# Paged attention over a cache of keys and values: eight pages laid partition-major instead of one page per slot

## The chip, the cores and the metric

The kernel runs on one core of one Trainium2 chip. The metric is device time of one execution in microseconds (us); lower is better. The median of three runs of the kernel before is 3718.3 us (3716.69 to 3718.43).

## The reference, cut to what matters

One inference step of a hybrid decoder: a prompt of 2048 tokens and a sample group of 8 sequences with 8 new tokens each. The change touches one mixer of the sample group, stick-breaking attention with 6 heads of 64 over a paged cache of 4096 past keys per sequence (32 pages of 128 keys, picked by a page table):

```python
past_k = pool_k[page_table].reshape(Bd, P, H_C, HEAD_DIM)
past_v = pool_v[page_table].reshape(Bd, P, H_C, HEAD_DIM)
...
z = einsum('bthe,bshe->bhts', q, k) * scale + b_sb
log_stay = where(mask, log_sigmoid(-z), 0.0)
later = cumsum(log_stay, axis=3, reverse=True) - log_stay
a = where(mask, exp(log_sigmoid(z) + later), 0.0)
return einsum('bhts,bshe->bthe', a, v)
```

So each weight needs the sum of `log_stay` over all later keys of its sequence. Each page of keys is 128 x 384 floats, 196,608 bytes, and so is each page of values.

## The kernel before, in words

The program is a row of phases with a barrier between them. The phase of the change is `stick_sample_phase`. It runs `N` = 32 steps: for each of the 8 sequences, 4 groups (`q`) of `NP` = 8 pages, last pages first. `n` is the step, `s = n % 2` picks the double buffers, 48 columns (`C`) are 6 heads by 8 new tokens.

- **Loads.** `PagedCache.load` (L2080) issues 8 DMAs a group, one a page. SyncE's queue (SP) carries keys into `KP`, GpSimd's queue (POOL) carries values into `VP`. A page fills slot `r` of the tile on all 128 partitions: partition p holds key p of the page, 1536 bytes. There are four buffers of each. A key buffer is refilled when the transposes of step n-4 are done, a value buffer when the value products of step n-4 are done. Groups 0 to 2 of the first sequence are loaded by the phase before (`EARLY` = 3); the other 29 groups of keys and of values load in this phase. Two of three tiles have names of an earlier phase, `cw_K` and `cw_V`.
- **TensorE** in each step, in this order: `logits(n,0)`, `turn(n+1)` for two of six banks, `logits(n,1)`, `back(n,0)` (L2724), `turn` for two banks, `back(n,1)`, `cumulate(n-1)` (L2735, L2736), `turn` for the last two banks (L2705), `values(n-1)` (L2748). In every fourth step from the sixth on, `cumulate` first does `fold_out` (L2692).
- **VectorE** adds the bias (`biased`, L2584), clamps to 40 (L2642), adds the sums to the logits (`exponents(n-1)`, L2599, followed by `total`, L2591, where there was a fold), starts the running sums (L2646), takes log1p against the logit (L2650, `L`), and makes eight dependent adds (L2654) that leave in `SL` the sums over slots. Between these it copies transposed keys out of PSUM (L2577).
- **ScalarE** does `exp` (L2543) and `ln` (L2545) of the clamped logits, then `weights(n-1)` (L2526): the `exp` that makes `T`, which `values(n-1)` reads. It also copies keys and logits.

`cumulate` of before makes the sum over later keys in PSUM, for all eight slots at once, 384 columns: a triangle of -1 times `L` gives later keys on later partitions of the same page (the key itself too), and a matrix of -1 times `SL` gives all keys of the slots before.

Of the kernel before, what the change touches and what calls it, by code (L numbers as in the profile page):

```python
# [10 lines left out]
ALU = mybir.AluOpType  # L11
# [3 lines left out]
P = 128  # L15
# [67 lines left out]
def wait_apart(eng, sem, value, passed):  # L83


    eng.wait_ge(sem, value)
    eng.sem_inc(passed, 1)
# [1968 lines left out]
class PagedCache:  # L2056


    NP, NG, EARLY = 8, 4, 3
# [16 lines left out]

    def load(self, eng, dst, src, landed, pages, q):

        for r in range(self.NP):
            eng.dma_start(dst[q][:, r, :], src[bass.ds(pages[self.NP - 1 - r], 1), :, :].rearrange("a p c -> p (a c)")).then_inc(landed[q], 16)  # L2080


def window_masks():
# [281 lines left out]
def stick_sample_phase(nc, A, S, O, G):  # L2365
# [4 lines left out]
    NP, PAIRS, HT_ = G.NP, 3, 2 * DT  # L2370
    NG, C = PAGES // NP, PAIRS * HT_
    N, HW = DB * NG, 32
    BANKS = 3
    FROM_ACT = (0, 2, 4)
    with ExitStack() as ctx:
        m = Mem(nc, ctx, "sc")
# [11 lines left out]
        ZB = [m.sb(f"ZB{i}", [P, NP, C]) for i in range(2)]  # L2388
        E = m.sb("E", [P, NP, C])
        L = [m.sb(f"L{i}", [P, NP, C]) for i in range(2)]  # L2390
        SL = [m.sb(f"SL{i}", [P, NP + 1, C]) for i in range(2)]
        AR = m.sb("AR", [P, NP, C])
        T = [m.sb(f"T{i}", [P, NP, PAIRS, HW]) for i in range(2)]
        SI = m.sb("SI", [P, DB, C])
# [6 lines left out]
        ident = m.sb("ident", [P, P])  # L2401
        fold = m.sb("fold", [P, HW])
        ntri = m.sb("ntri", [P, P])
        nones = m.sb("nones", [P, P])
        KTP = [m.ps(f"KTP{i}", [P, 4, P]) for i in range(BANKS)]
        ZT = m.ps("ZT", [P, 4 * P])
        Z2 = [m.ps(f"Z2{i}", [P, 4 * P]) for i in range(2)]
        APB = m.ps("AP", [P, 512])
        YP = m.ps("YP", [P, NC])
        consts = m.sem("consts")  # L2410
# [18 lines left out]
        l_ok = m.sem("l_ok")  # L2429
        s_ok = m.sem("s_ok")  # L2430
        arg_ok = m.sem("arg_ok")
        ar_ok = m.sem("ar_ok")
        a_ok = m.sem("a_ok")
        av_ok = m.sem("av_ok")
# [13 lines left out]
                eng.wait_ge(kt_v, u + 1 - a)  # L2448

        AP_ = APB[:, 0:NP * C].rearrange("p (r c) -> p r c", c=C)  # L2450
        FIN = APB[:, NP * C:NP * C + C].rearrange("p (g c) -> p g c", g=PAIRS)

        def folded(n):
# [3 lines left out]
        @block.gpsimd  # L2457
        def _(pool):
            pool.memset(ident[:, :], 0.0)
            pool.memset(fold[:, :], 0.0)  # L2460
            pool.memset(maskn[:, :, :], 0.0)
            for t in (ntri, nones):
                ins = pool.memset(t[:, :], -1.0)
            ins.then_inc(consts, 1)
            pool.wait_ge(consts, 1)
            pool.affine_select(out=ident[:, :], in_=ident[:, :], compare_op=ALU.not_equal, fill=1.0, base=0,
                               pattern=[[-1, P]], channel_multiplier=1).then_inc(consts, 1)
            pool.affine_select(out=ntri[:, :], in_=ntri[:, :], compare_op=ALU.is_ge, fill=0.0, base=0,
                               pattern=[[-1, P]], channel_multiplier=1).then_inc(consts, 1)

            pool.wait_ge(consts, 3)
            new = maskn[:, :, :].rearrange("p b (h t) -> p b h t", h=2)
            pool.affine_select(out=new, in_=new, compare_op=ALU.is_ge, fill=NEG, base=0,
                               pattern=[[-DT, DB], [0, 2], [0, DT]], channel_multiplier=1).then_inc(consts, 1)
            pool.wait_ge(consts, 4)
            pool.affine_select(out=new, in_=new, compare_op=ALU.is_gt, fill=NEG, base=0,
                               pattern=[[DT, DB], [0, 2], [1, DT]], channel_multiplier=-1).then_inc(consts, 1)

            for c in range(P // HW):
                pool.wait_ge(consts, 5 + c)  # L2480
                pool.affine_select(out=fold[:, :], in_=fold[:, :], compare_op=ALU.not_equal, fill=1.0, base=-c * HW,
                                   pattern=[[-1, HW]], channel_multiplier=1).then_inc(consts, 1)

            for q in range(G.EARLY, NG):
                G.load(pool, VP, A["cache_sb_v"], v_in, G.pages_of(mybir.EngineType.Pool, 0, q), q)
            with pool.Fori(1, DB) as b:
                for q in range(NG):
                    pages = G.pages_of(mybir.EngineType.Pool, b, q)
                    wait_apart(pool, av_ok, b * NG + (q - NG + 1), passed_pool)
                    G.load(pool, VP, A["cache_sb_v"], v_in, pages, q)  # L2490
# [69 lines left out]
        def _(dve):  # L2560
            dve.memset(QD[:, :, :, :], 0.0).then_inc(qz_ok, 1)
            dve.memset(SI[:, :, :], 0.0)
            for s in range(2):
                ins = dve.memset(T[s][:, :, :, :], 0.0)
# [3 lines left out]
            for h in range(2):  # L2568
                half = slice(h * HD, (h + 1) * HD)
                ins = dve.tensor_scalar(QD[half, :, :, h * DT:(h + 1) * DT].rearrange("p b g t -> p g b t"),  # L2570
                                        QL[half, :, :].rearrange("p g (b t) -> p g b t", t=DT), SCALE, None, ALU.mult)
# [23 lines left out]
            def exponents(n):  # L2595
                dve.wait_ge(arg_ok, n + 1)
                if n:
                    dve.wait_ge(a_ok, n)
                ins = dve.tensor_tensor(AR[:, :, :], ZB[n % 2][:, :, :], AP_[:, :, :], ALU.add)  # L2599
                if folded(n) is not None:  # L2600
                    ins = total(folded(n))
                ins.then_inc(ar_ok, 1)
# [12 lines left out]
            dve.wait_ge(zp_ok, 1)  # L2615
            dve.tensor_tensor(ZN[0][:, :, :], AP_[0:NS, :, :], BB[0:NS, :, :], ALU.add).then_inc(zn_ok, 1)
            dve.wait_ge(zn_ok, 1)
            dve.wait_ge(consts, 5)
            for g in range(PAIRS):
                ins = dve.tensor_tensor(ZN[1][:, :, g * HT_:(g + 1) * HT_], ZN[0][:, :, g * HT_:(g + 1) * HT_], maskn[:, :, :], ALU.add)  # L2620
            ins.then_inc(zn_ok, 1)
# [8 lines left out]
            for n in range(N):  # L2630
                s, (b, q) = n % 2, divmod(n, NG)
                if n + 1 < N:
                    keys(n + 1, 1)
                if n == 1:
                    dve.wait_ge(np_ok, 1)
                    for g in range(PAIRS):
                        ins = dve.tensor_copy(YN[:, :, g, :], APB[:, g * P:(g + 1) * P].rearrange("p (b c) -> p b c", c=HT_))
                    ins.then_inc(yn_ok, 1)
                biased(n, 0)
                biased(n, 1)  # L2640
                dve.wait_ge(zb_ok, 2 * n + 2)
                dve.tensor_scalar(E[:, :, :], ZB[s][:, :, :], 40.0, None, ALU.min).then_inc(zc_ok, 1)  # L2642
                if n:
                    exponents(n - 1)
                src = SI[:, b, :] if q == 0 else SL[1 - s][:, NP, :]
                dve.tensor_copy(SL[s][:, 0, :], src).then_inc(s_ok, 1)  # L2646
                if n + 1 < N:
                    keys(n + 1, 3)
                dve.wait_ge(sp_ok, n + 1)
                dve.tensor_tensor(L[s][:, :, :], ZB[s][:, :, :], E[:, :, :], ALU.max).then_inc(l_ok, 1)  # L2650
                dve.wait_ge(l_ok, n + 1)
                for r in range(NP):
                    dve.wait_ge(s_ok, n * (NP + 1) + r + 1)
                    dve.tensor_tensor(SL[s][:, r + 1, :], SL[s][:, r, :], L[s][:, r, :], ALU.add).then_inc(s_ok, 1)  # L2654
                    if n + 1 < N and r == 4:
                        keys(n + 1, 5)
                dve.wait_ge(s_ok, n * (NP + 1) + NP + 1)
                if q == 0 and b:
                    output(b - 1)
                if n == 0:  # L2660
                    dve.wait_ge(ap_ok, 1)
                    dve.tensor_tensor(AN[:, :, :], ZN[1][:, :, :], AP_[0:NS, :, :], ALU.add).then_inc(an_ok, 1)
            exponents(N - 1)
            output(DB - 1)
            dve.wait_ge(fin_ok, DB)
# [3 lines left out]
        def _(pe):  # L2669
            def new_logits():  # L2670
                pe.wait_ge(qd_ok, 1)
                for g in range(PAIRS):
                    ins = pe.matmul(AP_[0:NS, :, g * HT_:(g + 1) * HT_], KN[:, g, :], QD[:, :, g, 0:HT_], start=True, stop=True)
                ins.then_inc(zp_ok, 1)

            def new_sums():
                pe.wait_ge(consts, 9)
                pe.wait_ge(si_ok, 1)
                pe.matmul(AP_[0:NS, :, :], ntri[0:NS, 0:NS], SI[0:NS, :, :], start=True, stop=True).then_inc(ap_ok, 1)

# [45 lines left out]
                ins.then_inc(z_ok, 1)  # L2726

            def cumulate(n):
                pe.wait_ge(s_ok, (n + 1) * (NP + 1))
                pe.wait_ge(yn_ok, 1)  # L2730
                if n:
                    pe.wait_ge(ar_ok, n)
                if folded(n) is not None:
                    fold_out(folded(n))
                pe.matmul(AP_[:, :, :], ntri[:, :], L[n % 2][:, :, :], start=True, stop=False)  # L2735
                pe.matmul(AP_[:, :, :], nones[:, :], SL[n % 2][:, 0:NP, :], start=False, stop=True).then_inc(arg_ok, 1)  # L2736

            def values(n):

# [917 lines left out]
```

## Time and profile before

| | |
|---|---|
| median of three runs | 3718.3 us |
| profiled execution, own time | 3721.61 us |
| its span | 3720.0 us |
| stage of the change | about 1671 to 1971 us of the span, 32 steps |
| TensorE busy in 1757 to 1800 us | 40.66 of 43 us |
| DMA in the same stretch | share 1.01, 356 GB/s |

A row of the timeline gives start, busy time, engine, line, operation, output and inputs, and the number of instructions merged; brackets give the idle time before it and what ended it. A float32 matmul of the program shows as two instructions on TensorE (PE), each with a weight load (PEld). "DMA share" is the mean busy share of the core's 16 DMA engines.

### The profile page before, as it was taken

Reading aid. Unit: us, or ns where it says so; the run is one execution under the profiler, and the core shown is the slowest. Engines: PE = TensorE matmul, PEld = TensorE weight load, DVE = VectorE, ACT = ScalarE, POOL = GpSimd, SP = SyncE. Lnnn points to the kernel's source line nnn. Section 1 sums busy time; section 2 is a strip of 40 time slices with the busy share of each in tenths; the row PEclk is TensorE's granted clock in tenths of the full one; section 3 lists DMA queues with packets and bytes.
Section 4 is the critical chain, followed back from the end, with each engine's and each line's share of the span. In section 5 each row is a group of like instructions: output and inputs, shape, how many; then the busy total and the mean of one; then the engine's idle time right before and its main releaser. Section 6 shows DMA issues by size and latency. Waiting matters only on the chain. (4 is left out here: it accounts for less than half of the span.)

```text
span 3720.0 us, 61127 instructions
## 1 busy us (share of the span) xinstructions
PE 3405.9 (92%) x21973; PEld 2930.7 (79%) x21973; DVE 2045.5 (55%) x4143; ACT 1557.1 (42%) x3047; POOL 706.7 (19%) x986
## 2 busy tenths in 40 slices
PE   8999999989995999589997968999989999899996
PEld 7999999944443666356665858999989999899996
DVE  2211134468995665436664446656675665756664
ACT  3321122268882444224442225444454443544342
POOL 0111111156771334114440011000010000100000
PEclk9999999989996989789998988999999999999998
DMA  5654456421005541669984552434353444422222
GB/s 202 216 193 164 149 177 194 151 66 43 10 10 117 107 87 41 234 235 331 354 302 145 174 184 93 132 118 155 127 166 122 139 135 142 149 85 77 72 69 77
DMA packets 435826, 533.92 MB, mean 144 GB/s; under 512 B 93749, under 2 KB 370870, under 8 KB 430550
## 3 DMA queue, kind: packets, MB, share of 16 engines
q1 hardware_dynamic: 407214, 416.41, 36.1%
q10 hardware_dynamic: 11946, 63.40, 5.0%
q0 software_dynamic: 16384, 50.35, 3.8%
q8 instruction: 177, 2.90, 0.3%
q14 instruction: 105, 0.86, 0.1%
HBM read 436.28 MB, written 143.91 MB: 156 GB/s over the span
## 5 line engine op out<-in xcount | busy, mean ns | idle before, releaser
L3519 PE MATMUL p_DP<-p_UH,p_WH 128*128 128x352 f32 x1536 | 497.7, 324 | 20.7 <-issue 14.4
L3520 PE MATMUL p_DP<-p_UL,p_WH 128*128 128x352 f32 x1536 | 496.7, 323 | 0.0
L3521 PE MATMUL p_DP<-p_UH,p_WL 128*128 128x352 f32 x1536 | 496.6, 323 | 0.0
L3519 PE MATMUL p_UP<-p_TH,p_WH 128*128 128x352 f32 x1344 | 439.4, 327 | 53.0 <-DVE p_TL L3429 36.9
L3520 PE MATMUL p_UP<-p_TL,p_WH 128*128 128x352 f32 x1344 | 434.1, 323 | 0.0
L3521 PE MATMUL p_UP<-p_TH,p_WL 128*128 128x352 f32 x1344 | 434.0, 323 | 0.0
L916 PE MATMUL p_PP<-p_WH,p_HH 128*128 128x384 f32 (+1 forms) x1224 | 420.1, 343 | 9.2 <-DVE p_WL L618 4.8
L917 PE MATMUL p_PP<-p_WL,p_HH 128*128 128x384 f32 (+1 forms) x1224 | 408.5, 334 | 0.0
L918 PE MATMUL p_PP<-p_WH,p_HL 128*128 128x384 f32 (+1 forms) x1224 | 407.9, 333 | 0.0
L603 ACT ACTIVATE p_PT<-p_PP,p_rs 128x384 f32<-128x384 f32 (+1 forms) x153 | 87.3, 570 | 539.3 <-PE p_PP L918 539.3
L3519 PEld LDWEIGHTS p_DP<-p_UH,p_WH 128*128 128x128 f32 x1536 | 290.9, 189 | 23.0 <-issue 21.8
L3519 PEld LDWEIGHTS p_UP<-p_TH,p_WH 128*128 128x128 f32 x1344 | 254.9, 190 | 58.2 <-issue 32.3
L3463 DVE TENSOR_TENSOR p_acc<-p_DP,p_acc 128x352 f32<-128x352 f32 x336 | 171.1, 522 | 223.4 <-PE p_DP L3521 223.4
L3520 PEld LDWEIGHTS p_DP<-p_UL,p_WH 128*128 128x128 f32 x1536 | 290.8, 189 | 0.0
L3521 PEld LDWEIGHTS p_DP<-p_UH,p_WL 128*128 128x128 f32 x1536 | 290.7, 189 | 0.0
L1070 POOL TENSOR_TENSOR pc_W<-pc_G,pc_PR 128x512 f32<-128x512 f32 (+2 forms) x240 | 245.5, 1039 | 102.4 <-DVE pc_PR L1169 92.8
L3520 PEld LDWEIGHTS p_UP<-p_TL,p_WH 128*128 128x128 f32 x1344 | 255.6, 190 | 0.0
L3521 PEld LDWEIGHTS p_UP<-p_TH,p_WL 128*128 128x128 f32 x1344 | 254.8, 190 | 0.0
L757 DVE COPY p_QK<-p_QP 128x384 f32<-128x384 f32 (+1 forms) x85 | 49.7, 585 | 356.0 <-PE p_QP L817 356.0
L916 PEld LDWEIGHTS p_PP<-p_WH,p_HH 128*128 128x128 f32 x1224 | 233.1, 190 | 13.0 <-DVE p_WL L618 6.1
L917 PEld LDWEIGHTS p_PP<-p_WL,p_HH 128*128 128x128 f32 x1224 | 233.5, 191 | 0.0
L918 PEld LDWEIGHTS p_PP<-p_WH,p_HL 128*128 128x128 f32 x1224 | 232.8, 190 | 0.0
(445 smaller groups left out, 6677.9 us busy)
## 6 DMA issues: line engine op xcount, KB each, us to landing
p_WU<-in_w_up SPq DMA_DIRECT2D x48, 1024.0 KB, 5.4
p_WD<-in_w_down SPq DMA_DIRECT2D x192, 256.0 KB, 2.9
cw_K<-in_cache_sb_k SPq DMA_DIRECT2D x192, 192.0 KB, 4.3
cw_V<-in_cache_sb_v POOLq DMA_DIRECT2D x192, 192.0 KB, 5.1
out_s_wk<-in_cache_win_k ACTq DMA_DIRECT2D x64, 382.5 KB, 3.5
out_s_wv<-in_cache_win_v ACTq DMA_DIRECT2D x64, 382.5 KB, 4.2
p_HH<-scratch_xh SPq DMA_DIRECT2D x34, 512.0 KB, 4.8
p_HL<-scratch_xl SPq DMA_DIRECT2D x34, 512.0 KB, 5.5
```

The costliest lines, as they stand in the source:

```text
L603: act.activation(PT[v % 2][:, a - o:e - o], PP[bank(3 * v + b)][:, 0:e - a], ACT.Copy, scale=rs[:, t:t + 1]).then_inc(blk_ok, 1)
L757: dve.tensor_copy(QK[v % 2][:, 3 * i:3 * i + k, :], QP[n % 2 if p < 2 else 0][:, 0:k, :]).then_inc(qk_ok, 1)
L916: pe.matmul(out, HH[s][:, k, :], wh, start=(k == 0), stop=False)
L917: pe.matmul(out, HH[s][:, k, :], wl, start=False, stop=False)
L918: ins = pe.matmul(out, HL[s][:, k, :], wh, start=False, stop=(k == KD - 1))
L1070: pool.tensor_tensor(W[x % NW][:, i, h, 0:w], G[u % NR][:, 0:w], PR[x % 2][:, i, h, 1:w + 1], ALU.mult).then_inc(w_ok, 1)
L3463: dve.tensor_tensor(a, down_bank(i), a, ALU.add).then_inc(ev_v, 1)
L3519: pe.matmul(out, hi, rhi, start=first, stop=False, skip_group_check=True)
L3520: pe.matmul(out, hi, rlo, start=False, stop=False, skip_group_check=True)
L3521: return pe.matmul(out, lo, rhi, start=False, stop=last, skip_group_check=True)
```

## The change

Eight pages are laid partition-major: page i of the group goes to partitions 16i to 16i+15, and a partition holds 8 neighbouring keys of the page (12,288 bytes in one run). The same tile, the same bytes, the same number of DMAs, other partitions. With that order of keys the later keys of a key are: later slots on its own partition, and everything on later partitions. VectorE now makes in-partition sums in `L` itself (seven adds, last slot to first), subtracts the whole of `L` from the logits, and TensorE only needs the totals of each partition: two products of 48 columns in place of two of 384. A carry tile `CR` takes the place of `SL`.

```diff
     def load(self, eng, dst, src, landed, pages, q):
-        for r in range(self.NP):
-            eng.dma_start(dst[q][:, r, :], src[bass.ds(pages[self.NP - 1 - r], 1), :, :].rearrange("a p c -> p (a c)")).then_inc(landed[q], 16)
+        n = P // self.NP
+        for i in range(self.NP):
+            page = src[bass.ds(pages[i], 1), :, :].rearrange("a (p r) c -> (a p) (r c)", r=self.NP)
+            eng.dma_start(dst[q][i * n:(i + 1) * n, 0:self.NP, :].rearrange("p r c -> p (r c)"), page).then_inc(landed[q], 16)
...
-            for t in (ntri, nones):
+            for t in (ntri, nlate, nones):
                 ins = pool.memset(t[:, :], -1.0)
...
+            pool.affine_select(out=nlate[:, :], in_=nlate[:, :], compare_op=ALU.is_gt, fill=0.0, base=0,
+                               pattern=[[-1, P]], channel_multiplier=1).then_inc(consts, 1)
...
-                ins = dve.tensor_tensor(AR[:, :, :], ZB[n % 2][:, :, :], AP_[:, :, :], ALU.add)
+                dve.wait_ge(own_ok, n + 1)
+                ins = dve.tensor_tensor(AR[:, :, :], ZB[n % 2][:, :, :], LATER[:, None, :].broadcast_to([P, NP, C]), ALU.add)
...
-                src = SI[:, b, :] if q == 0 else SL[1 - s][:, NP, :]
-                dve.tensor_copy(SL[s][:, 0, :], src).then_inc(s_ok, 1)
+                if q == 0:
+                    dve.tensor_copy(CR[s][:, :], SI[:, b, :]).then_inc(s_ok, 1)
+                else:
+                    dve.tensor_tensor(CR[s][:, :], CR[1 - s][:, :], L[1 - s][:, 0, :], ALU.add).then_inc(s_ok, 1)
...
-                for r in range(NP):
-                    dve.wait_ge(s_ok, n * (NP + 1) + r + 1)
-                    dve.tensor_tensor(SL[s][:, r + 1, :], SL[s][:, r, :], L[s][:, r, :], ALU.add).then_inc(s_ok, 1)
-                    if n + 1 < N and r == 4:
+                for i, r in enumerate(reversed(range(NP - 1))):
+                    dve.wait_ge(s_ok, n * NP + i + 1)
+                    dve.tensor_tensor(L[s][:, r, :], L[s][:, r + 1, :], L[s][:, r, :], ALU.add).then_inc(s_ok, 1)
+                    if n + 1 < N and i == 4:
                         keys(n + 1, 5)
-                dve.wait_ge(s_ok, n * (NP + 1) + NP + 1)
+                dve.wait_ge(s_ok, (n + 1) * NP)
+                dve.tensor_tensor(ZB[s][:, :, :], ZB[s][:, :, :], L[s][:, :, :], ALU.subtract).then_inc(own_ok, 1)
...
-                pe.matmul(AP_[:, :, :], ntri[:, :], L[n % 2][:, :, :], start=True, stop=False)
-                pe.matmul(AP_[:, :, :], nones[:, :], SL[n % 2][:, 0:NP, :], start=False, stop=True).then_inc(arg_ok, 1)
+                pe.matmul(LATER, nlate[:, :], L[n % 2][:, 0, :], start=True, stop=False)
+                pe.matmul(LATER, nones[:, :], CR[n % 2][:, :], start=False, stop=True).then_inc(arg_ok, 1)
```

`LATER` is the first 48 columns of the same PSUM bank. The rest of the diff counts semaphores anew.

## Rows read from the trace of the kernel before

**Rows 1.** The first line of the page.

```profile
span 3720.0 us, 61127 instructions
```

**Rows 2.** Windows: length, busy time and instructions of each engine, granted clock, DMA share, GB/s.

```profile
core 0: us, PE busy (x) PEld busy (x) DVE busy (x) ACT busy (x) POOL busy (x), PEclk, DMA share, GB/s
1757.00:1800.00 43.00, 40.66 (x484) 28.09 (x482) 29.06 (x87) 21.64 (x40) 20.71 (x39) 1.00 1.01 356
```

**Rows 3.** Waits, 1700 to 1960 us: total us, times, longest.

```profile
POOL cw_V L2080 <- PE sc_YP L2748: 77.0, 18, 5.0
```

**Rows 4.** Timeline of one step without a fold, 1782 to 1794 us.

```profile
1782.48 0.84 PE L2735 MATMUL sc_AP<-sc_L,sc_ntri 128*128 128x384 f32 x2
...
1783.08 0.36 DVE L2642 TENSOR_SCALAR sc_E<-sc_ZB 128x384 f32<-128x384 f32 x1
1783.16 0.81 PE L2736 MATMUL sc_AP<-sc_SL,sc_nones 128*128 128x384 f32 x2
1783.47 0.53 ACT L2543 ACTIVATE sc_E<-sc_E 128x384 f32<-128x384 f32 x1 [0.96 <-DVE sc_E L2642]
...
1783.80 1.04 PE L2705 MATMUL sc_KTP<-sc_ident,cw_K 128*128 128x128 f32 x8
...
1784.01 0.56 DVE L2599 TENSOR_TENSOR sc_AR<-sc_ZB,sc_AP 128x384 f32<-128x384 f32 x1 [0.57 <-PE sc_AP L2736]
1784.03 0.52 ACT L2545 ACTIVATE sc_E<-sc_E 128x384 f32<-128x384 f32 x1
...
1784.60 0.52 ACT L2526 ACTIVATE sc_T<-sc_AR 128x384 f32<-128x384 f32 x1
...
1785.26 1.52 PE L2748 MATMUL sc_YP<-cw_V,sc_T 128*32 128x128 f32 x48 [0.42 <-ACT sc_T L2526]
...
1788.76 0.69 DVE L2577 COPY sc_KT<-sc_KTP 128x512 f32<-128x512 f32 x1 [0.62 <-PE sc_KTP L2705]
...
1793.94 1.52 PE L2748 MATMUL sc_YP<-sc_VP,sc_T 128*32 128x128 f32 x48 [0.42 <-ACT sc_T L2526]
```

**Rows 5.** Timeline of one step with a fold, 1737 to 1741 us.

```profile
1737.21 0.77 PE L2692 MATMUL sc_AP<-sc_fold,sc_YS 128*128 128x16 f32 x6
...
1738.76 0.52 ACT L2545 ACTIVATE sc_E<-sc_E 128x384 f32<-128x384 f32 x1
...
1739.41 0.56 DVE L2599 TENSOR_TENSOR sc_AR<-sc_ZB,sc_AP 128x384 f32<-128x384 f32 x1 [1.24 <-PE sc_AP L2736]
...
1740.28 0.52 ACT L2526 ACTIVATE sc_T<-sc_AR 128x384 f32<-128x384 f32 x1 [1.00 <-DVE sc_YA L2591]
```

**Rows 6.** Timeline of the end of the stage, 1964 to 1972 us.

```profile
1964.78 0.91 PE L2735 MATMUL sc_AP<-sc_L,sc_ntri 128*128 128x384 f32 x2 [0.36 <-DVE sc_SL L2654]
...
1966.43 0.55 DVE L2599 TENSOR_TENSOR sc_AR<-sc_ZB,sc_AP 128x384 f32<-128x384 f32 x1 [1.71 <-PE sc_AP L2736]
...
1970.81 0.37 DVE L2591 TENSOR_TENSOR sc_YA<-sc_AP,sc_YN 64x24 f32<-64x24 f32 x2 [1.00 <-PE sc_AP L2692]
```

**Rows 7.** One tile's instructions, `L`: count, ns min/median/max, first and last start.

```profile
L2654 DVE TENSOR_TENSOR sc_SL<-sc_SL,sc_L x256: 197/208/211, 1684.7 to 1964.5; 128x48 f32<-128x48 f32 x128
L2650 DVE TENSOR_TENSOR sc_L<-sc_ZB,sc_E x32: 547/548/559, 1684.1 to 1962.2; 128x384 f32<-128x384 f32 x32
```

**Rows 8.** DMA, 1693 to 1966 us: 40 slices, then queue, packets, MB, share.

```profile
GB/s 221 336 346 370 364 371 372 329 357 362 353 323 365 359 371 362 360 342 302 343 379 372 373 367 302 373 377 374 340 356 349 337 374 362 240 231 224 12 0 4
...
q0 software_dynamic: 14336, 44.05, 45.3%
q1 hardware_dynamic: 30617, 41.81, 44.6%
```

**Rows 9.** Windows in other phases: 128-partition store, 64-partition store, 64-partition load.

```profile
3712.70:3713.90 1.20, 0.00 (x0) 0.00 (x0) 0.56 (x2) 0.54 (x3) 0.00 (x0) 0.50 0.96 393
3717.30:3718.30 1.00, 0.00 (x0) 0.00 (x0) 0.00 (x0) 0.00 (x0) 0.00 (x0) 0.50 0.99 209
...
208.40:208.70 0.30, 0.30 (x4) 0.30 (x3) 0.00 (x0) 0.00 (x0) 0.00 (x0) 1.00 1.02 205
```

More of the change, by code:

```diff
@@ L2390, in stick_sample_phase @@
         L = [m.sb(f"L{i}", [P, NP, C]) for i in range(2)]
-        SL = [m.sb(f"SL{i}", [P, NP + 1, C]) for i in range(2)]
+        CR = [m.sb(f"CR{i}", [P, C]) for i in range(2)]
         AR = m.sb("AR", [P, NP, C])
@@ L2403, in stick_sample_phase @@
         ntri = m.sb("ntri", [P, P])
+        nlate = m.sb("nlate", [P, P])
         nones = m.sb("nones", [P, P])
@@ L2431, in stick_sample_phase @@
         arg_ok = m.sem("arg_ok")
+        own_ok = m.sem("own_ok")
         ar_ok = m.sem("ar_ok")
@@ L2450, in stick_sample_phase @@
         AP_ = APB[:, 0:NP * C].rearrange("p (r c) -> p r c", c=C)
+        LATER = APB[:, 0:C]
         FIN = APB[:, NP * C:NP * C + C].rearrange("p (g c) -> p g c", g=PAIRS)
@@ L2469, in _ @@
                                pattern=[[-1, P]], channel_multiplier=1).then_inc(consts, 1)
-            pool.wait_ge(consts, 3)
+            pool.affine_select(out=nlate[:, :], in_=nlate[:, :], compare_op=ALU.is_gt, fill=0.0, base=0,
+                               pattern=[[-1, P]], channel_multiplier=1).then_inc(consts, 1)
+            pool.wait_ge(consts, 4)
             new = maskn[:, :, :].rearrange("p b (h t) -> p b h t", h=2)
@@ L2474, in _ @@
                                pattern=[[-DT, DB], [0, 2], [0, DT]], channel_multiplier=1).then_inc(consts, 1)
-            pool.wait_ge(consts, 4)
+            pool.wait_ge(consts, 5)
             pool.affine_select(out=new, in_=new, compare_op=ALU.is_gt, fill=NEG, base=0,
@@ L2479, in _ @@
             for c in range(P // HW):
-                pool.wait_ge(consts, 5 + c)
+                pool.wait_ge(consts, 6 + c)
                 pool.affine_select(out=fold[:, :], in_=fold[:, :], compare_op=ALU.not_equal, fill=1.0, base=-c * HW,
@@ L2617, in _ @@
             dve.wait_ge(zn_ok, 1)
-            dve.wait_ge(consts, 5)
+            dve.wait_ge(consts, 6)
             for g in range(PAIRS):
@@ L2676, in new_sums @@
             def new_sums():
-                pe.wait_ge(consts, 9)
+                pe.wait_ge(consts, 10)
                 pe.wait_ge(si_ok, 1)
@@ L2728, in cumulate @@
             def cumulate(n):
-                pe.wait_ge(s_ok, (n + 1) * (NP + 1))
+                pe.wait_ge(s_ok, (n + 1) * NP)
                 pe.wait_ge(yn_ok, 1)
```

## The prediction, made before the changed kernel ran

> **What bounds the kernel now.** I read the page first. The span is 3720.0 us [rows 1]; the changed phase takes about 300 us of it, from 1671 to 1971 us. All else is untouched, so the whole question lies in those 300 us.
>
> The windows come second. In a stretch of the stage TensorE is busy 40.66 of 43 us at full clock, and in the same stretch the 16 DMA engines have a share of 1.01 at 356 GB/s [rows 2]. Two resources look full. Which one sets the pace is told by the waits: the queue that loads values sat idle 77 us in 18 waits for TensorE's value products [rows 3], and no wait of TensorE for a DMA appears in that view. So the loads run ahead and are held back by TensorE, and TensorE sets the pace now. But the DMA engines have nothing to spare at that pace: a step takes 1793.94 - 1785.26 = 8.68 us [rows 4] and moves 16 pages of 196,608 bytes, 3.146 MB, so it asks for 362 GB/s.
>
> The timeline comes third, since TensorE is not alone in its chain. The reader is to see in [rows 4] that `values(n-1)` begins at 1785.26 after 0.42 us of waiting for ScalarE's `T`. ScalarE's order is exp at 1783.47, ln at 1784.03, `T` at 1784.60, without a gap to speak of. That run starts from VectorE's clamp at 1783.08, which follows `back(n,1)`, and that stands before `cumulate` on TensorE. So `cumulate`, from 1782.48 to 1783.80, lies beside the chain that sets the step, not in it.
>
> **The change part by part: TensorE.** `cumulate` issues four instructions of 384 columns, 1783.80 - 1782.48 = 1.32 us [rows 4]. The nearest row for narrow ones on full weights is the fold: six of 16 columns in 0.77 us, 0.13 us each, paced by weight loads [rows 5]. Four of 48 columns then take 0.52 us. From below, 0.13 each is the floor; from above, nothing suggests over 0.2. Saved: 0.80 us a step.
>
> Where does that go? In a step without a fold `exponents` starts when VectorE is free of the clamp, 1783.08 + 0.36 = 1783.44, in place of 1784.01 [rows 4]. It ends at 1784.00. But ScalarE is in ln until 1784.55, so `T` moves from 1784.60 to 1784.57: 0.03 us. TensorE finishes its transposes 0.80 us earlier and waits 0.8 us more for `T`. In 25 steps: 25 x 0.03 = 0.75 us.
>
> In the 7 steps with a fold, `T` waits 1.00 us for VectorE [rows 5], which waited 1.24 us for `cumulate`. With `cumulate` 0.80 us shorter `T` starts at 1739.48, still after ln's end at 1739.28. All 0.80 us is gained: 7 x 0.80 = 5.6 us.
>
> At the end of the stage nothing covers `cumulate` of the last step: 1964.78, then `exponents` at 1966.43 [rows 6]. It gains 0.80, and 0.21 for one running sum fewer [rows 7]: 1.0 us. The added wait `own_ok` is for a subtraction of 0.55 us that ends about 1965.05, before the new start 1965.42, so it costs nothing.
>
> **VectorE.** Each step loses one add of 0.208, turns a copy of much the same size into an add, and gains a subtraction of 128x384 with both operands in SBUF, 0.548 us [rows 7]: +0.35 us. After the running sums VectorE waits 0.62 us for a transpose before it copies keys at 1788.76 [rows 4]; the earlier `exponents` lets `L` start at most 0.2 us sooner. So +0.35 is covered by 0.62. Where an output copy stands in that place too (7 steps), it eats the cover and the key copy is late by a few tenths; the bias add behind it has an idle time of its own before it. Without any cover it would cost 32 x 0.35 = 11 us. I take 0. The broadcast operand in `exponents` has the same 384 results from the same PSUM bank: 0. The two added instructions on GpSimd come once: 0 in the sum, a few tenths at most. Behind the new wait on VectorE stand the carry add and a key copy; as it is met long before it is reached, nobody waits.
>
> By engines alone the sum is 0.75 + 5.6 + 1.0 = 7.35 us saved, 3718.3 - 7.3 = 3711 us. That is 0.2%, just what a measurement of this kernel can tell from no change.
>
> **The loads.** The number of DMAs and the bytes stay, and so does the issuing. What changes is where a page lands: on 16 partitions instead of 128. The gain side: pieces grow from 1536 to 12,288 bytes. The values' queue already has larger packets (44.05 MB in 14336) than the keys' (41.81 MB in 30617) and pays 45.3/44.05 = 1.03% of the window a MB against 1.07% [rows 8], so larger pieces would save 2 to 4% of DMA time.
>
> The loss side. A store of 128 partitions ran at 393 GB/s with a share of 0.96. The store of 64 partitions at the end of the program ran at 209 GB/s with a share of 0.99, and a load into 64 partitions had 205 GB/s at 1.02 [rows 9]. So engines that are just as busy move half as much when only half of the partitions are touched, in either direction. A page on 16 partitions touches an eighth. Against that, several pages are in flight on each queue, to different blocks of 16, and engines that got ahead can work on another block than those behind.
>
> The Trainium skill, "SBUF — State Buffer", section "Door 1: The DMA port swizzle", says the same in ports: DMA bandwidth goes by how many of 16 ports a transfer's partitions reach, 64 partitions reach 8, and 16 partitions reach 4, with 104 GB/s measured. By that rule the traces' 209 is 8 ports; one page at a time would give an estimated 91.2 MB / 104 GB/s = 877 us for the stage, far above what I forecast.
>
> What counts in the sum is the rate R in the mix. In this phase 29 groups of keys and values load: 29 x 3.146 = 91.2 MB. They start at about 1671, and after the last has landed some 22 us of work remain (two and a half steps). The stage then ends at 1671 + 91.2/R + 22 instead of 1971. R needs 91.2/278 us = 328 GB/s for no change. Bounds: 356 GB/s, that of full tiles [rows 2], where nothing is lost; and 209, that of 64 partitions [rows 9], where the pages in flight on both queues are worth half of the partitions. I take 250 GB/s, nearer to the row of partial tiles than to that of full ones, since at most times neighbouring blocks will be written by several engines at once: 91.2/250 = 365 us, end at 2058, +87 us. The gain on TensorE is hidden then. The profiled execution's own time is 3721.6 us, 3.3 us over the median, so 3721.6 + 87 - 3.3 = 3805 us.
>
> **The rivals.**
>
> *Spread: the loads keep up.* Engines that fall behind on one block and get ahead on another could spread themselves over all partitions, with up to four groups queued on each side. For it: the depth of buffers, and the queue's own waits [rows 3]. Against: a share of 1.01 already [rows 2], so at least 92% of full rate (328 of 356) must be kept. Then the time is 3711 us, or within 0.2% of before if the loads take back a few us. This is the case on the other side; it decides where R passes 328 GB/s.
>
> *Lockstep: all engines on one or two blocks at a time.* Then R falls under 209; at 64 partitions' rate scaled to a quarter of the partitions' worth, 140 GB/s, loads take 651 us, the end is 2344, +373 us: about 4090 us. For it: the split of each page over all engines at once. Against: nothing ties an engine to the others within a queue.
>
> *VectorE becomes the bound.* +11 us at most, 3722 us with the other gains, if the 0.62 us idle time is not there. I see little for it.
>
> **How the numbers follow.** Loads bind at 209 to 320 GB/s: 0.50, +30 to +160 us, its own range 3745 to 3880. Lockstep, over +160: 0.09. Loads keep up: 0.39, of which 0.21 give over 0.2% and 0.18 stay within it. VectorE: 0.02, within or just slower. So slower 0.60, same 0.19, faster 0.21. The range for 8 in 10 takes in the spread case and goes up to R = 177 GB/s (+237 us): 3706 to 3955 us. The predicted time is that of the likeliest case, 3805 us.
>
> **What would show it.** If the forecast holds: in the middle of the stage the DMA share stays near 1.0 or above while GB/s falls to about 250; the wait of the POOL queue for TensorE is gone and the first transpose of a step and the value products wait for DMAs; steps last some 12 us; TensorE is well under 90% busy. If the loads keep up: 8.68 us steps, `values` waits 1.2 us for `T` instead of 0.42, fold steps are 0.8 us shorter. `cumulate` should show four instructions in about 0.5 us in any case, and the new subtraction 0.55 us. The forecast is wrong if GB/s stays at 350 with pages on 16 partitions, or if it falls under 200.

## The result, and the profile after

The changed kernel takes 3974.98 us (median of four, 3965.64 to 4019.42) against 3717.99 us (3716.69 to 3718.43): ratio 1.0715, 95% interval 1.0634 to 1.0796. It is 257 us slower. The forecast was slower, at 3805 us, with a range that ended at 3955. Direction held, and the loads are what binds, as forecast; their rate was forecast far too high. Two later groups of runs, on other occasions, gave 4061 and 4057 us for the same program, with single runs from 3979 to 4089. That spread belongs to the result: where a comparison below is between groups, the spread is said beside it. A ratio is taken over the executions that the record counts as undisturbed, so it can differ by up to 1% from the quotient of two medians.

The windows of the changed kernel, in the stretch shown in [rows 2] and over the stage:

```profile
core 0: us, PE busy (x) PEld busy (x) DVE busy (x) ACT busy (x) POOL busy (x), PEclk, DMA share, GB/s
1757.00:1800.00 43.00, 20.83 (x200) 14.74 (x200) 12.46 (x35) 9.13 (x17) 7.75 (x16) 0.74 1.01 155
...
1693.00:2200.00 507.00, 285.31 (x2871) 193.78 (x2869) 187.16 (x534) 131.20 (x243) 111.99 (x231) 0.79 1.02 179
```

The reader is to see two columns at once. The DMA share is what it was, 1.01, and GB/s went from 356 to 155, 179 over the stage. The DMA engines are as busy and move half. TensorE is busy for half of the time, and its granted clock, 1.00 in this stretch before, is 0.74 on average.

The waits of the changed kernel, 1700 to 2180 us (total us, times, longest), answer to [rows 3]:

```profile
POOL cw_V L2082 <- PE sc_YP L2759: 263.3, 21, 18.2
...
PE sc_KTP L2716 <- DMA cw_K<-in_cache_sb_k: 137.0, 20, 14.1
...
PE sc_KTP L2716 <- DMA sc_KP<-in_cache_sb_k: 38.9, 6, 7.7
```

The two last lines did not exist before: the first transpose of a step waits for its keys, 176 us in 26 waits. The value products, which were forecast to wait for DMAs too, do not. The first line is a trap. The wait of GpSimd for TensorE was forecast to be gone; it is longer, 263 us in this window of 480 us in place of 77 in 260, so one could take TensorE for the bound. But TensorE itself is held up by keys; a buffer comes free only when its late step is done. The chain has to be followed to the one that waits for nobody.

The DMA view, same columns as [rows 8], and one line of the issues with KB and us from issue to landing, 1693 to 2200 us:

```profile
q0 software_dynamic: 7343, 45.21, 50.7%
q1 hardware_dynamic: 7358, 45.12, 50.4%
...
cw_K<-in_cache_sb_k SPq DMA_DIRECT2D x168, 192.0 KB, 49.5
```

The values' queue moved 45.21 MB, 3679 pieces of 12,288 bytes, in 50.7% of 507 us on 16 engines: 1.12 us a piece, 11 GB/s an engine while it serves that queue. A page of keys lands 49.5 us after its issue.

TensorE and VectorE did as forecast, or a little better. The timeline of a step, with the columns of [rows 4]:

```profile
1908.88 0.35 PE L2746 MATMUL sc_AP<-sc_L,sc_nlate 128*128 128x48 f32 x2
...
1909.06 0.39 PE L2747 MATMUL sc_AP<-sc_CR,sc_nones 128*128 128x48 f32 x2
...
1909.28 1.06 PE L2716 MATMUL sc_KTP<-sc_ident,cw_K 128*128 128x128 f32 x8
...
1911.50 1.52 PE L2759 MATMUL sc_YP<-sc_VP,sc_T 128*32 128x128 f32 x48 [1.16 <-ACT sc_T L2533]
...
1913.74 0.56 DVE L2668 TENSOR_TENSOR sc_ZB<-sc_ZB,sc_L 128x384 f32<-128x384 f32 x1
```

`cumulate` lasts from 1908.88 to 1909.28, 0.40 us (1.32 before, forecast 0.52); the value products wait 1.16 us for `T` (0.42 before, forecast 1.2); the subtraction takes 0.56 us (forecast 0.55). From one step's value products to the next it is about 17 us for most of the stage, where 8.68 was measured before and 12 was forecast.

Where the 259 us of the profiled execution are: the first transpose of the stage starts at 1686.2 in place of 1671.0, 15 us; the stage from there to its last add lasts 537 us in place of 300, 237 us; what follows lasts 1755.5 us against 1749, 6 to 7 us. Those 6 to 7 us are not the change's: the same program's profiles in the two later groups (`after_again`, `after_third`) have 1748 and 1749 us there. The 15 us lie in the phase before. The keys' pages of the first three groups are loaded there beside the cached windows, and its last value products wait for a window of values, which they did not before (timeline of the changed kernel):

```profile
1662.33 3.20 PE L2337 MATMUL sd_YP<-cw_V,sd_PT 128*32 128x128 f32 x52 [16.77 <-DMA cw_V<-in_cache_win_v]
```

### The profile page after: what moved, and what is told of

The parts are those of the page before. It is cut to its first block and busy times, and to the rows that moved or that the text cites. A ratio compares the mean times of both kernels' runs of the same rounds, so it can differ in the third digit from the quotient of the medians.

```text
span 3978.7 us, 61099 instructions
## 1 busy us (share of the span) xinstructions
PE 3437.0 (86%) x21973; PEld 2950.6 (74%) x21973; DVE 2055.3 (52%) x4143; ACT 1554.3 (39%) x3047; POOL 691.6 (17%) x988
```

## The experiments

**The two halves of the change.** `sums_alone`: the new arithmetic, the old `load`.

```diff
-        n = P // self.NP
-        for i in range(self.NP):
-            page = src[bass.ds(pages[i], 1), :, :].rearrange("a (p r) c -> (a p) (r c)", r=self.NP)
-            eng.dma_start(dst[q][i * n:(i + 1) * n, 0:self.NP, :].rearrange("p r c -> p (r c)"), page).then_inc(landed[q], 16)
+        for r in range(self.NP):
+            eng.dma_start(dst[q][:, r, :], src[bass.ds(pages[self.NP - 1 - r], 1), :, :].rearrange("a p c -> p (a c)")).then_inc(landed[q], 16)
```

> The new arithmetic on the old layout (a page fills a slot of all 128 partitions); the sums over later keys are then taken in an order that is not the reference's, so only the time counts. Theory 1 (where the pages land costs all of it): 3711 us, 7 us or 0.2% under before, with steps of 8.65 us, fold steps 0.8 us shorter, and 356 GB/s in the stage. Rival (the new arithmetic on VectorE and its new wait cost a part of the 257 us): above 3722 us.

Measured: 3710.15 us against 3717.04, ratio 0.9979 (0.9970 to 0.9988). Theory 1 stands: the new arithmetic costs nothing, so the loss comes with the layout. Its timeline, a step with a fold and one without:

```profile
1738.23 0.52 ACT L2550 ACTIVATE sc_E<-sc_E 128x384 f32<-128x384 f32 x1
...
1738.83 0.52 ACT L2531 ACTIVATE sc_T<-sc_AR 128x384 f32<-128x384 f32 x1
...
1748.15 1.52 PE L2757 MATMUL sc_YP<-cw_V,sc_T 128*32 128x128 f32 x48 [1.16 <-ACT sc_T L2531]
...
1755.60 0.52 ACT L2550 ACTIVATE sc_E<-sc_E 128x384 f32<-128x384 f32 x1
...
1756.03 0.51 ACT L2531 ACTIVATE sc_T<-sc_AR 128x384 f32<-128x384 f32 x1
...
1756.68 1.52 PE L2757 MATMUL sc_YP<-sc_VP,sc_T 128*32 128x128 f32 x48 [1.16 <-ACT sc_T L2531]
```

A plain step lasts 1756.68 - 1748.15 = 8.53 us, not 8.65. `T` starts 0.43 us after ln starts, so before ln's shown end; I had it wait for that end. In the fold step `T` follows ln by 0.60 us, where it was 1.52 us in [rows 5]. A step with a fold lasts 8.73 us in place of 9.63. The windows of the stretch 1757 to 1800 us:

```profile
1757.00:1800.00 43.00, 37.77 (x504) 27.50 (x500) 31.54 (x90) 21.68 (x41) 21.63 (x40) 1.00 1.04 370
```

With the old layout and shorter steps the loads follow, 370 GB/s: the 356 GB/s at a share of 1.01 in [rows 2] was TensorE's pace and not yet the engines' limit.

`layout_alone`: the old arithmetic with the new `load` (the same diff the other way round).

> The old arithmetic on the new layout (page i on partitions 16i to 16i+15); only the time counts. Theory 1: 3975 us within 15 us, since the loads set the pace and TensorE's 0.8 us a step lie under them; about 180 GB/s in the stage. Rival (arithmetic and layout share the loss): clearly under 3950 us.

Measured: 4053.79 us, ratio 1.0882 (1.0850 to 1.0913). Against the first group's 3975 us it looked 79 us slower than the full change, outside of both expectations. So the changed kernel itself, without an edit, ran in the next group as `after_again`.

> The changed kernel once more, beside the others of this group on the same chip: 3975 us (3965 to 4020 before). If it comes out near 4050, the group before ran on a chip or in conditions that slow all blocked layouts, and the 79 us between it and the old arithmetic on the new layout mean nothing.

Measured: 4061.15 us, ratio 1.0952 (1.0876 to 1.1029). So the 79 us lie within what the same program differs by from one group to the next, and no cost of the old arithmetic on the new layout can be told apart from it. The difference is in the rate of the loads: from 1693 to 2200 us the profiled execution of `layout_alone` (4072 us) moved 147 GB/s, as did that of the changed kernel in a third group (`after_third`, 4069 us), and those of the changed kernel at 3980 and 3979 us moved 179. What sets it is open; within the one group of `after_again` the four executions go from 3979 to 4089.

**Piece size or place.** `one_dma_a_group` writes the very layout of the change, with the same pieces, but by one DMA over 128 partitions. It leaves out the page table, so it measures and does not replace the kernel; the rest of its edit counts the landed DMAs anew:

```diff
-        n = P // self.NP
-        for i in range(self.NP):
-            page = src[bass.ds(pages[i], 1), :, :].rearrange("a (p r) c -> (a p) (r c)", r=self.NP)
-            eng.dma_start(dst[q][i * n:(i + 1) * n, 0:self.NP, :].rearrange("p r c -> p (r c)"), page).then_inc(landed[q], 16)
+        group = src[self.NP * q:self.NP * (q + 1), :, :].rearrange("a (p r) c -> (a p) (r c)", r=self.NP)
+        eng.dma_start(dst[q][:, 0:self.NP, :].rearrange("p r c -> p (r c)"), group).then_inc(landed[q], 16)
...
```

> One DMA a group in place of eight: eight pages that lie side by side in the pool (picked by the group's number, not by the page table) go to all 128 partitions, in the very layout of the change, 12,288 bytes a partition. Same bytes, same piece size, but each DMA touches all partitions. Only the time counts. Theory 5 (where one DMA's engines write is the cause, the size of pieces is not): over 340 GB/s wherever the loads bind, 3705 to 3720 us. Rival (pieces of 12,288 bytes are slow as such): over 3900 us.

Measured: 3707.53 us against 3718.01, ratio 0.9976 (0.9966 to 0.9986). `small_pieces` keeps the 16-partition blocks and takes the old pieces:

```diff
-            page = src[bass.ds(pages[i], 1), :, :].rearrange("a (p r) c -> (a p) (r c)", r=self.NP)
-            eng.dma_start(dst[q][i * n:(i + 1) * n, 0:self.NP, :].rearrange("p r c -> p (r c)"), page).then_inc(landed[q], 16)
+            page = src[bass.ds(pages[i], 1), :, :].rearrange("a (r p) c -> p (a r) c", r=self.NP)
+            eng.dma_start(dst[q][i * n:(i + 1) * n, 0:self.NP, :], page).then_inc(landed[q], 16)
```

> Page i on partitions 16i to 16i+15 as in the changed kernel, but partition p of the block takes keys p, p+16, ... so that the source comes in pieces of 1536 bytes as in the kernel before; order of keys not the reference's, only the time counts. Theory 5: as slow as the changed kernel on the same chip, within 50 us, about 180 GB/s. Rival (large pieces are the cause): under 3800 us.

Measured: 4060.18 us, ratio 1.0931 (1.0913 to 1.0950). Its measure beside it:

> The changed kernel beside this group on the same chip, as the measure for small_pieces: between 3966 and 4089 us, the values seen so far.

Measured: 4056.77 us, ratio 1.0819 (1.0736 to 1.0902). The pair settles it: large pieces over all partitions cost nothing, small pieces on 16 partitions cost everything. `one_dma_a_group` also issues one DMA in place of eight and reads the same neighbouring pages for every sequence, but neither explains it: `sums_alone` and `small_pieces` have the same pages by the table, the same pieces of 1536 bytes and eight DMAs a group each, and differ in the partitions that a page goes to, 3710 against 4060 us. The windows of the stretch 1757 to 1800 us, first `one_dma_a_group`:

```profile
1757.00:1800.00 43.00, 37.76 (x489) 27.41 (x489) 31.01 (x89) 21.66 (x40) 2.64 (x5) 1.00 0.96 369
```

then `small_pieces`:

```profile
1757.00:1800.00 43.00, 19.08 (x192) 12.86 (x192) 12.45 (x35) 8.66 (x16) 8.51 (x16) 0.74 1.08 143
```

And the values' queue of `one_dma_a_group`, 1700 to 1900 us:

```profile
q0 software_dynamic: 3327, 36.24, 44.7%
```

36.24 MB are 2949 pieces in 44.7% of 200 us on 16 engines: 0.49 us a piece of 12,288 bytes, against 1.12 us in blocks. The larger pieces did save something: `sums_alone` has a share of 1.04 at 370 GB/s, `one_dma_a_group` 0.96 at 369. It bought no time, as the stage lasts 290.5 us in the first and 290.7 in the second.

**How many places.** `pages_on_64` and `pages_on_32` (R = 2 or 4 keys on a partition, a page on 128/R neighbours):

```diff
-        n = P // self.NP
+        R, F = 2, 2    # pages_on_32: 4, 4
+        n = P // R
...
-            page = src[bass.ds(pages[i], 1), :, :].rearrange("a (p r) c -> (a p) (r c)", r=self.NP)
-            eng.dma_start(dst[q][i * n:(i + 1) * n, 0:self.NP, :].rearrange("p r c -> p (r c)"), page).then_inc(landed[q], 16)
+            h, g = i % R, i // R
+            page = src[bass.ds(pages[i], 1), :, :].rearrange("a (p r) c -> (a p) (r c)", r=R)
+            eng.dma_start(dst[q][h * n:(h + 1) * n, g * R:(g + 1) * R, :].rearrange("p r c -> p (r c)"), page).then_inc(landed[q], 16)
```

> Pages laid on 64 partitions, two neighbouring keys on a partition, pieces of 3072 bytes, pages alternating between the halves; the arithmetic is that of the changed kernel, so the order of keys is not the reference's and only the time counts. Theory 1a: each page can move at 209 GB/s as the 64-partition store did, and the two queues and the alternation fill the rest: GB/s in the stage over 300, time under 3760 us. Rival (share of partitions touched sets the rate strictly): 209 GB/s, about 3880 us.

> Pages on 32 neighbouring partitions, four keys on each, pieces of 6144 bytes; only the time counts. If the number of partitions sets the rate, it lies halfway between 16 neighbours and 64: about 3900 to 3950 us. If it is the ports of the Trainium skill (SBUF - State Buffer, section Door 1: 32, 64 and every eighth of 128 all reach 8), it is as stride_8 and pages_on_64: 3820 to 3860 us, 228 to 243 GB/s.

`stride_8`: 16 partitions a page again, but spread; source, pieces and number of DMAs are those of the change.

```diff
-            eng.dma_start(dst[q][i * n:(i + 1) * n, 0:self.NP, :].rearrange("p r c -> p (r c)"), page).then_inc(landed[q], 16)
+            eng.dma_start(dst[q][i:P:self.NP, 0:self.NP, :].rearrange("p r c -> p (r c)"), page).then_inc(landed[q], 16)
```

> Page i on every eighth partition from i (i, i+8, ... i+120) in place of 16 neighbours; the same 16 pieces of 12,288 bytes a page, on 16 partitions; the triangle of later keys is not permuted with it, so only the time counts. Theory 1a (what counts is which places a page's partitions reach): GB/s in the stage goes from 179 to 250 or more, the time under 3850 us; by the port table of the Trainium skill (SBUF - State Buffer, section Door 1) such a page reaches 8 ports in place of 4. Rival 2 (16 partitions, or one large piece an engine, are slow as such): 3975 us within 15.

Measured: 3822.76 us on 64 partitions (ratio 1.0284, 1.0267 to 1.0301), 3809.77 on 32 (1.0237, 1.0188 to 1.0286), 3860.28 on every eighth (1.0391, 1.0373 to 1.0408). Windows, 1800 to 1900 us, in that order:

```profile
1800.00:1900.00 100.00, 68.14 (x767) 46.95 (x765) 49.52 (x141) 33.67 (x62) 30.87 (x60) 0.90 1.03 242
```

```profile
1800.00:1900.00 100.00, 66.03 (x686) 43.80 (x684) 44.08 (x124) 30.57 (x57) 27.55 (x56) 0.86 1.02 225
```

```profile
1800.00:1900.00 100.00, 64.06 (x708) 43.92 (x699) 45.79 (x132) 31.04 (x57) 28.58 (x60) 0.88 1.02 228
```

So 32 and 64 partitions are alike, and 16 spread ones are near to them. `stride_8` differs from the changed kernel in nothing but which 16 partitions a page goes to, and is 201 us faster in the same group by medians, with no overlap (3845 to 3864 against 3979 to 4089). From 16 to 64 the number of partitions alone is not what counts. All three stay well under the 356 to 370 GB/s of pages on all 128 partitions, so such spreading gives back a part of the loss only. I expected more of 64: 3760 us or less, or 3880. The Trainium skill, "SBUF — State Buffer", section "Door 1: The DMA port swizzle", gives 8 of 16 ports to each of these three and 4 to 16 neighbours; the traces agree with that rule in which kernels are alike, 242, 225 and 228 GB/s against 184 of the changed kernel in the same window. The port itself shows in no trace here.

**Who collides with whom.** Four kernels change only the order of issue, or one queue. `order_spread` and `order_same`:

```diff
-        for i in range(self.NP):
+        for i in (0, 1, 4, 5, 2, 3, 6, 7):    # order_same: (0, 2, 4, 6, 1, 3, 5, 7)
```

> The changed kernel with the pages of a group issued as 0, 1, 4, 5, 2, 3, 6, 7 on both queues; layout, bytes and result are the same. Theory 1a (engines collide on the places that they write, and pages that follow each other should write different places): faster than the changed kernel by 50 us or more, GB/s in the stage above 200 in place of 179. The Trainium skill, SBUF - State Buffer, section Door 1, gives blocks 0, 1, 4 and 5 four disjoint sets of ports, and blocks 0 and 2 the same one. Rival 2 (one piece of 12,288 bytes an engine is slow as such, or all engines run in step on one page at a time): 3975 us within 15, whatever the order.

> The changed kernel with the pages of a group issued as 0, 2, 4, 6, 1, 3, 5, 7 on both queues; the result is the same. Theory 1a: slower than the changed kernel by 30 us or more, since blocks that follow each other (0 and 2, 4 and 6) would be the same place for an engine by the port table of the Trainium skill (same section). Rival 2: 3975 us within 15, as with any other order.

Measured: 3968.68 us (ratio 1.0674, 1.0608 to 1.0740) and 4069.63 us (1.0942, 1.0867 to 1.1017). `order_spread` is 92 us under `after_again`, but not clear of the first group's 1.0715; `order_same` is like `after_again`, so the loss that I expected of it did not come. Within the spread of the changed kernel this is inconclusive for both. Two of the four executions of `order_spread` (3900 and 3942 us) lie below every one of the changed kernel (3966 to 4089), which hints at a gain and does not show it.

`values_offset`:

```diff
-        for i in range(self.NP):
+        for i in (range(self.NP) if landed is self.k_in else (4, 5, 6, 7, 0, 1, 2, 3)):
```

> The changed kernel with the pages of values issued as 4, 5, 6, 7, 0, 1, 2, 3 and those of keys as before; the result is the same. Theory 3 (the two queues of an engine collide with each other, K and V of the same block): faster than the changed kernel by 50 us or more. Rival (engines collide within a queue, the other queue's block does not matter on average): within 20 us of the changed kernel on the same chip.

Measured: 3895.99 us, ratio 1.0455 (1.0389 to 1.0520), 165 us under the changed kernel in the same group, and its slowest execution, 3915 us, is under the fastest of the changed kernel in any group, 3966. So the two queues do slow each other less when they write far apart. That it is the block which they share is the reading that fits; no trace shows a single collision.

`keys_blocked`: blocks for the keys, the old `load` for the values.

```diff
+        if landed is not self.v_in:
+            return self.blocks(eng, dst, src, landed, pages, q)
+        for r in range(self.NP):
+            eng.dma_start(dst[q][:, r, :], src[bass.ds(pages[self.NP - 1 - r], 1), :, :].rearrange("a p c -> p (a c)")).then_inc(landed[q], 16)
+
+    def blocks(self, eng, dst, src, landed, pages, q):
```

> Keys on 16-partition blocks as in the changed kernel, values in the old layout on all 128 partitions; the two no longer match, so only the time counts. If collisions within one queue matter beside those between the queues, the keys alone cost a good part: 3830 to 3930 us. If it is only the two queues in step that collide, nearly nothing is lost: under 3750 us.

Measured: 3955.27 us, ratio 1.0637 (1.0619 to 1.0656), beyond what I gave it. Its waits, 1700 to 1950 us, and its values' queue, 1700 to 1900 us:

```profile
PE sc_YP L2766 <- DMA cw_V<-in_cache_sb_v: 61.1, 8, 13.6
...
q0 software_dynamic: 4750, 14.59, 41.2%
```

It is now the values, whose own layout was not touched, that TensorE waits for: 85 us for both tiles of values, and 7 us for keys. The values' queue needs 41.2% of 200 us on 16 engines for 14.59 MB, 90 us of one engine a MB; in `sums_alone`, with the same load of values, it is 36.39 MB in 50.5%, 44 us a MB. A queue on 16-partition blocks slows the other queue as well, and most of the loss is there with one blocked queue.

**Can it be had without the loss?** Spread pages, and the two queues apart:

```diff
+        for i in (range(self.NP) if landed is self.k_in else (4, 5, 6, 7, 0, 1, 2, 3)):
...
+            eng.dma_start(dst[q][i:P:self.NP, 0:self.NP, :].rearrange("p r c -> p (r c)"), page).then_inc(landed[q], 16)
```

> Every page on every eighth partition, and the pages of values issued as 4, 5, 6, 7, 0, 1, 2, 3, those of keys as 0 to 7; the triangle is not permuted with it, so only the time counts. Theory 4 (both queues of an engine advance in step, so what one page of keys and one page of values reach together sets the rate): near the old rate, over 320 GB/s in the stage in place of 228, time 3712 to 3740 us. In ports of the Trainium skill (SBUF - State Buffer, section Door 1) pages 0 to 3 reach 8 and pages 4 to 7 the other 8. Rival (each engine's own 12,288-byte pieces or collisions within a queue hold it at 228 GB/s): 3860 us.

> Pages on 64 partitions with two keys on each, keys issued as 0, 1, 2, ... and values as 1, 0, 3, 2, ..., so that a page of keys and its neighbour of values lie in opposite halves; order of keys not the reference's, only the time counts. Theory 4: over 320 GB/s in place of 243, time 3712 to 3740 us. Rival (the queues are not in step): 3823 us as without the offset.

Measured: 3782.82 us (ratio 1.0174, 1.0158 to 1.0189), and 3816.04 us (1.0275, 1.0257 to 1.0293). `stride_8_offset` reached 286 GB/s late in the stage and 251 early; both missed 3740 us. Against the kernels without the offset, which ran in another group, spread pages gained 77 us by it and pages on 64 partitions 7 us, so the two queues in step are not the whole of the loss. The version whose triangle matches it (the mark shows what is left out):

```diff
...
+            pool.tensor_copy(later1[:, :].rearrange("p (r i) -> p i r", i=NP), later0[:, :].rearrange("p (i r) -> p i r", i=NP)).then_inc(turned_ok, 1)
+            pool.wait_ge(turned_ok, 1)
+            for i in range(NP):
+                pool.dma_start(nlate[i:P:NP, :], later1[i * (P // NP):(i + 1) * (P // NP), :]).then_inc(late_in, 16)
...
+                pe.wait_ge(late_in, 16 * NP)
```

> The version with every eighth partition, values offset by four pages, and the triangle of later keys permuted to match (columns by a copy on GpSimd, rows by eight small DMAs at the start), so the result is the reference's. Theory 4: as stride_8_offset plus at most 3 us at the start, 3712 to 3740 us; it could reach the 3710 us of the new arithmetic alone if the loads keep up fully. Rival: 3860 us.

Measured: 3812.86 us, ratio 1.0243 (1.0216 to 1.0269). It is 162 us under the change's first group and 248 under its slowest, and loses to the kernel before by 98. It also missed its own expectation against `stride_8_offset`: 30 us slower in the same group, where 3 were given. In the profiles 7.5 us of it lie before the first transpose (1677.4 against 1669.9) and 21 in the stage, at 259 against 267 GB/s from 1800 to 1900 us; no run says why. No version with the reference's order of keys beat the kernel before.

## Why the prediction was wrong in size

**The bound before: right.** TensorE set the pace with the DMA engines nearly full beside it (356 GB/s, where `sums_alone` drew 370); `sums_alone` shortened TensorE's chain and the whole with it.

**TensorE's saving: the way right, the size near by luck.** The sum was 7.35 us; `sums_alone` gives 6.9 us by medians, but its stage is 9.5 us shorter in the profiles (290.5 against 300.0). Two terms were small: 0.15 us a plain step in place of 0.03, since `T` starts before the shown end of ln, and 0.90 a step with a fold in place of 0.80, since `cumulate` takes 0.40 us, 0.46 behind a fold, and not 0.52; the 0.13 us an instruction that I called the floor was not one. With them the sum is 25 x 0.15 + 7 x 0.90 + 1.0 = 11 us, more than the stage shows. VectorE's +0.35 us was covered, as said, and the added wait cost nothing that shows.

**The gain of larger pieces: there, and worth nothing.** `one_dma_a_group` had 0.96 of share for the same rate at which `sums_alone` had 1.04, more than the 2 to 4% of the forecast, and its stage is as long.

**The rate R: the step that failed.** "I take 250 GB/s, nearer to the row of partial tiles than to that of full ones", it says. Measured: 179 GB/s over the stage, under the 200 that the forecast itself named as the sign of being wrong. The formula was sound: 91.2 MB at 179 GB/s are 509 us, end at 1671 + 509 + 22 = 2202, +231 us; with the stage starting 15 us later, 246 of the 257 us. What was wrong is the bound below. I took 209 GB/s of the 64-partition store as the floor of the likeliest case, on the idea that pages in flight on both queues amount to half of the partitions. `pages_on_64` itself ran at 242, so that row was a safe floor for pages on 64 partitions, and none for pages on 16 neighbours. Neighbouring blocks in flight did not add up to 64 partitions' worth: the same pages on 16 spread partitions ran at 228 (`stride_8`), and blocked keys also held up the values' queue (`keys_blocked`). Why engines that write to neighbouring partitions are slow is read from these differences; no trace shows it directly. The upper bound of the case has a slip as well: at 320 GB/s the formula gives +7 us, and the +30 us that stand beside it belong to 296 GB/s.

**A term left out.** The loads of the first three groups lie in the phase before. The sum left them out, as if the edit touched only the 29 groups of the stage; they delayed a window there and with it the stage by 15 us.

**The rivals.** Lockstep was priced at 140 GB/s and +373 us with a chance of 0.09. The measured +257 us lies between it and the forecast, beyond the +160 us at which the likeliest case ended, so only this 0.09 covered it; the stretch at 155 GB/s is near its rate. "Nothing ties an engine to the others within a queue" was the argument against, and it was too weak: the runs point at the place that they write as the tie. The rival that the loads keep up is refuted.

## What to carry to other kernels

Look at where each single DMA lands, not only at what a buffer holds in the end: from 1757 to 1800 us the same layout ran at 369 GB/s by one DMA over all partitions, and at 155 by eight DMAs of 16 partitions each. A DMA share near 1 says that the engines are occupied, not that they move bytes; read it beside GB/s. When loads run at full share already, cost every edit of a load as if it were on the path.

## What the runs showed that I had not expected

A blocked queue slows one that is laid well: with only the keys in blocks the kernel lost 240 us (3955 against 3715), where both in blocks lost 257 to 344 in their three groups, and the waits moved to the values. And the changed kernel is not steady: 3966 to 4089 us for one and the same program, where the kernel before stayed within 3707 to 3726 us on all occasions. Colliding loads alone do not explain that, as `small_pieces` (4056 to 4065 us) and `keys_blocked` (3950 to 3961) hardly varied in their groups; what does is open.
